# Six gate pairs per layer by seven block products instead of eight

### Which function is being tuned?

```python
proj = x @ w_in + b_in            # x [576, 1024]; r_a and r_b are 1024 columns each
...
y_a = y_a.reshape(b, t, W_A) * jax.nn.silu(g_a)
y_b = y_b.reshape(b, t, W_B) * jax.nn.silu(g_b)
merged = jax.nn.sigmoid(r_a) * (y_a @ w_pa) + jax.nn.sigmoid(r_b) * (y_b @ w_pb)
x = layer_norm(ALPHA * x + merged @ w_out, ln_g, ln_b)
```

### What does the change do?

Round J = 0 stays. For J = 1 to 3 a gate pair (units 2J and 2J+1 of RA, or of RB) is a 2 x 2 block product: weights A11 and A21 are the first contraction half of both units (as A[unit][half]: A11, A12 of unit 0, A21, A22 of unit 1), tokens in halves B11, B12, B21, B22. Seven block products, each 4 slices x 3 matmuls of 288 columns, replace eight. Their left sides are A11, S2, A12, S1, S4, S3, A22 with four weight sums S made by VectorE per pair; their right sides are x or one of four token sums t1 to t4, made once per layer by VectorE (14 steps of 128 x 1152) and split by ScalarE and VectorE. The sums in the result are formed by VectorE from PSUM (`combine`, 7 steps of 288 per pair), one by accumulation in PSUM. Weights from here on go in quarters of 128x512 in four slots: one operation of ScalarE, one of GpSimd, 12 matmuls (24 for a PR or WO quarter). Steps 0 to 3 of the token sums stand behind the last gate products, steps 4 to 11 between the products of y with its gate and the last two low parts of y. PR 1 has PSUM banks of its own; in later rounds banks are handed out in a ring of eight. The token and weight sums take space of other tiles, so `bias_near` is loaded again in each layer, and x is brought back from DRAM later than before. `scale_and_shift_x` moves behind the last merge.

```diff
+SUMS = ("A21+A22", "S1-A11", "A12-S2", "A11-A21")
+ST_LEFT = ("A11", "S2", "A12", "S1", "S4", "S3", "A22")
+ST_BANK = (0, 1, 0, 2, 3, 4, 5)
+TOKEN_SUM_AT = {13: (0,), 14: (1, 2), 15: (3,)}
...
+                def quarter_product(Q, out, moving, go_on=False):
+
+                    pe.wait_ge(s_qlo_w, L * NQ + Q + 1)
+                    _, hi, lo = quarter_views(Q)
+                    bh, bl = moving
+                    for k in range(4):
+                        for i, (a, b) in enumerate(((hi, bh), (hi, bl), (lo, bh))):
+                            last = mm(out, a[:, k, :], b[:, k, :], start=(k == 0 and i == 0 and not go_on),
+                                      stop=(k == 3 and i == 2), skip_group_check=True)
+                    return last
+
+                def pair_products(kind, J):
+
+                    for i in range(7):
+                        if i == 2:
+                            pe.wait_ge(s_st, L * 7 * N_PAIR + 7 * pair_of(kind, J) + 1)
+                        else:
+                            bank_free(kind, J, ST_BANK[i])
+                        if J == 1 and kind == "RA" and i == 1:
+                            pe.wait_ge(s_tf, L * 14 + 11)
+                        if J == 1 and kind == "RA" and i == 6:
+                            pe.wait_ge(s_tf, L * 14 + 14)
+                        quarter_product(QAT[(kind, J, i)], ps[:, tail_bank(kind, J, ST_BANK[i]), 0:HALF], ST_RIGHT[i],
+                                        i == 2).then_inc(s_qdone, 1)
...
+                for J in range(1, 4):
+                    pair_products("RA", J)
+                    pair_products("RB", J)
+                    merge_products(2 * J)
+                    merge_products(2 * J + 1)
...
+                    src, hi, _ = quarter_views(Q)
+                    act_f(hi, src, ACT.Copy).then_inc(s_qhi_w, 1)
...
+                    if n == 1:
+                        act.wait_ge(s_gate, L * 8 + 8)
+                        token_sum_hi(t1_hi[:, :, :], t1[:, :, :], 3)
+                        token_sum_hi(t3_hi[:, :, :], t3, 6)
+                        token_sum_hi(t2_hi[:, :, :], t24, 8)
...
+                def token_sums_late():
+
+                    token_sum_step(6, t24, b22[0], t1[:, :, :], ALU.subtract)
+                    token_sum_step(7, t24, t24, b22[1], ALU.add)
+                    dve.wait_ge(s_th, L * 4 + 1)
+                    token_sum_step(8, t1_lo[:, :, :], t1[:, :, :], t1_hi[:, :, :].bitcast(f32), ALU.subtract)
+                    dve.wait_ge(s_th, L * 4 + 2)
+                    token_sum_step(9, t3_lo[:, :, :], t3, t3_hi[:, :, :].bitcast(f32), ALU.subtract)
+                    dve.wait_ge(s_th, L * 4 + 3)
+                    token_sum_step(10, t2_lo[:, :, :], t24, t2_hi[:, :, :].bitcast(f32), ALU.subtract)
+                    token_sum_step(11, t24, b21[0], t24, ALU.subtract)
...
                     for n in HALVES_AT[p - 1]:
                         gate_half(n)
+                        for step in TOKEN_SUM_AT.get(n, ()):
+                            token_sum_early(step)
...
+                token_sum_early(4)
+                token_sum_early(5)
+                token_sums_late()
                 for n, i in enumerate(Y_ORDER[6:]):
                     dve.wait_ge(s_yhi, L * 8 + 7 + n)
                     v.tensor_tensor(late_y_lo[:, i, :], qy[:, y_row(i), :], late_y_hi[:, i, :].bitcast(f32),
                                     ALU.subtract).then_inc(s_ylo_v, 1)
+                token_sum_step(12, t24, t24, b21[1], ALU.add)
...
+                for J in range(1, 4):
+                    combine("RA", J, (0,))
+                    weight_sums("RB", J, (0,))
+                    combine("RA", J, (1,))
+                    weight_sums("RB", J, (1,))
+                    combine("RA", J, (2,))
+                    combine("RB", J, (0, 1, 2))
+                    merge(2 * J)
+                    if J < 3:
+                        weight_sums("RA", J + 1, (0, 1))
+                    merge(2 * J + 1)
+                if L == 0:
+                    scale_and_shift_x()
...
+                def quarter_rest(Q):
+
+                    pool.wait_ge(s_qhi_w, L * NQ + Q + 1)
+                    src, hi, lo = quarter_views(Q)
+                    g.tensor_tensor(lo, src, hi.bitcast(f32), ALU.subtract).then_inc(s_qlo_w, 1)
```

More of the change, by code:

```diff
@@ L70, in arrived_at @@
     return sum(DMAS[n] for n in range(c % 2, c + 1, 2))
+T0 = U[("RA", 2)]
 GROUP = []
-for _k, _m in UNITS[:N_WO]:
+for _k, _m in UNITS[:T0]:
     GROUP.append(GROUP[-1] + (2 if UNITS[len(GROUP) - 1][0] == "PR" else 1) if GROUP else 0)
@@ L78, with pair_of, quarter_of_pair, tail_bank @@
 assert NG % 2 == 0
+SUMS = ("A21+A22", "S1-A11", "A12-S2", "A11-A21")
+ST_LEFT = ("A11", "S2", "A12", "S1", "S4", "S3", "A22")
+ST_BANK = (0, 1, 0, 2, 3, 4, 5)
+QUARTERS = []
+for _J in range(1, 4):
+    QUARTERS += [(k, _J, i) for k in ("RA", "RB") for i in range(7)]
+    QUARTERS += [("PR", m, i) for m in (2 * _J, 2 * _J + 1) for i in range(2)]
+Q_WO = len(QUARTERS)
+QUARTERS += [("WO", q, i) for q in range(4) for i in range(2)]
+NQ = len(QUARTERS)
+N_USED = NQ - 2
+QAT = {x: n for n, x in enumerate(QUARTERS)}
+N_PAIR = 6
+TOKEN_SUM_AT = {13: (0,), 14: (1, 2), 15: (3,)}
+def pair_of(kind, J):
+    return 2 * (J - 1) + (kind == "RB")
+def quarter_of_pair(P):
+    return QAT[(("RA", "RB")[P % 2], P // 2 + 1, 0)]
+BANK_USES = []
+for _J in range(1, 4):
+    BANK_USES += [(k, _J, i) for k in ("RA", "RB") for i in range(6)]
+    BANK_USES += [("PR", m, 2 * i + h) for m in (2 * _J, 2 * _J + 1) for i in range(2) for h in range(2)]
+BANK_AT = {x: n for n, x in enumerate(BANK_USES)}
+def tail_bank(kind, n, i):
+    return BANK_AT[(kind, n, i)] % 8
+def quarters_through(c):
+    kind, n, _ = CHUNKS[c]
+    return QAT[(kind, n, 6)] + 1 if kind in ("RA", "RB") else QAT[(kind, 2 * n + 1, 1)] + 1
 def groups_through(u):
@@ L402, in unit_views, with weight_sum, weight_block, quarter_views @@
             return src, dst[0], dst[1]
+        t3 = stage[:, :, :].rearrange("p a n -> p (a n)")[:, 0:4 * HALF].rearrange("p (k n) -> p k n", k=4)
+        t24 = x_nat[:, :, :].rearrange("p a n -> p (a n)")[:, 12 * HALF:16 * HALF].rearrange("p (k n) -> p k n", k=4)
+        def weight_sum(i):
+            return w_sums[:, i, :, :]
+        def weight_block(J, kind, name):
+            k8 = raw[CHUNK_OF[U[(kind, 2 * J)]] % 2][:, :].rearrange("p (k c) -> p k c", k=8)
+            unit, half = int(name[1]) - 1, int(name[2]) - 1
+            return k8[:, 4 * half:4 * half + 4, 128 * unit:128 * unit + 128]
+        def quarter_views(Q):
+            kind, n, i = QUARTERS[Q]
+            cols = slice(512 * (Q % 2), 512 * (Q % 2) + 512)
+            hi, lo = (x[Q % 4 // 2][:, cols] for x in (w_hi, w_lo))
+            if kind == "WO":
+                c = CHUNK_OF[N_WO + n]
+                return raw[c % 2][:, :].rearrange("p (k c) -> p k c", k=4)[:, 2 * (n % 2) + i, :], hi, lo
+            hi, lo = (x.rearrange("p (k c) -> p k c", k=4) for x in (hi, lo))
+            if kind == "PR":
+                k8 = raw[CHUNK_OF[U[("PR", n)]] % 2][:, :].rearrange("p (k c) -> p k c", k=8)
+                return k8[:, 4 * i:4 * i + 4, 128 * (n % 2):128 * (n % 2) + 128], hi, lo
+            name = ST_LEFT[i]
+            src = weight_sum(int(name[1]) - 1) if name[0] == "S" else weight_block(n, kind, name)
+            return src, hi, lo
         def sig_slot(kind, m):
@@ L543, in wait_evacuated @@
                     if g >= 2:
-                        u = max(n for n in range(N_WO) if GROUP[n] <= g - 2)
+                        u = max(n for n in range(T0) if GROUP[n] <= g - 2)
                         if UNITS[u][0] == "PR":
@@ L573, in dense @@
                             mv = [(late_y_hi[:, 4 * i + k, :], late_y_lo[:, 4 * i + k, :]) for k in range(4)]
-                            product(GROUP[u] + i, st[4 * i:4 * i + 4], mv, 128)
+                            product(GROUP[u] + i, st[4 * i:4 * i + 4], mv, 128, 4 * m + 2 * i)
                         return
@@ L899, in _, with bank_free @@
                 stick_values(NP - 1)
-                for u in range(N_G + A_UNITS, N_WO):
+                for u in range(N_G + A_UNITS, T0):
                     dense(u)
+                def bank_free(kind, n, i):
+                    at = BANK_AT[(kind, n, i)]
+                    if at < 8:
+                        pe.wait_ge(s_mul, L * 16 + at // 2 + 1)
+                        return
+                    kind, n, i = BANK_USES[at - 8]
+                    if kind == "PR":
+                        pe.wait_ge(s_mul, L * 16 + 2 * n + i // 2 + 1)
+                    elif i == 0:
+                        pe.wait_ge(s_c11, L * N_PAIR + pair_of(kind, n) + 1)
+                    else:
+                        pe.wait_ge(s_st, L * 7 * N_PAIR + 7 * pair_of(kind, n) + (0, 2, 6, 4, 5, 7)[i])
@@ new lines, in merge_products @@
+                def merge_products(m):
+                    for i in range(2):
```

(181 more changed lines are left out.)

116 lines of the change are left out of this document (84 added, 32 removed).

### What does the profiler show before the change?

The page is one execution under the profiler, slowest core; times in us unless marked ns, Lnnn a source line. Parts: engine busy times, 40 slices in busy tenths (PEclk is TensorE's granted clock), DMA queues, the critical chain, the costliest instruction groups (busy, mean ns, idle before and its releaser), DMA issues.

```text
span 1027.5 us, 18418 instructions
## 1 busy us (share of the span) xinstructions
PE 997.2 (97%) x7368; PEld 909.4 (89%) x7368; DVE 615.5 (60%) x1213; ACT 485.3 (47%) x836; POOL 520.6 (51%) x454
## 2 busy tenths in 40 slices
PE   6999999999999999999999999899999999999996
PEld 5889997778899999997888999777889999999875
DVE  8389998879944210541755899988898420110147
ACT  6574336659947222223135533565888632222320
POOL 2526556535657544656334465545466474544540
PEclk9999999999999999999999999999999999999999
DMA  7621542111112325223342133301111222332312
GB/s 225 199 77 59 168 147 87 43 42 42 42 42 83 123 83 185 83 83 122 94 174 91 44 94 128 128 1 43 42 42 42 83 83 82 129 138 83 118 46 93
DMA packets 70121, 95.45 MB, mean 93 GB/s; under 512 B 4482, under 2 KB 61300, under 8 KB 69396
## 3 DMA queue, kind: packets, MB, share of 16 engines
q1 hardware_dynamic: 66084, 82.69, 24.8%
q0 software_dynamic: 3776, 11.50, 3.2%
q10 hardware_dynamic: 176, 0.07, 0.0%
HBM read 81.04 MB, written 14.79 MB: 93 GB/s over the span
## 4 chain that ended last, share of the span: by engine, by line
PE 82%; DVE 12%; ACT 2%; issue 2%; POOL 1%; DMA 0%; DVEq 0%; ACTq 0%; POOLq 0%
PE ps L558 37%; PE ps L912 11%; PE ps L865 10%; PE ps L780 4%; DVE attn L1512 3%; DVE top L1509 3%; PE ps L582 2%; PE ps L801 2%; PE ps L759 2%; PE ps L840 2%; PE ps L819 2%; DVE attn L1485 2%; PE ps L741 2%; PE ps L606 2%; PE ps L682 1%
## 5 line engine op out<-in xcount | busy, mean ns | idle before, releaser
L1752 POOL TENSOR_TENSOR w_lo<-raw,w_hi 128x512 fp32r<-128x512 f32 x115 | 155.3, 1351 | 365.5 <-ACT w_hi L963 365.3
L558 PE MATMUL ps<-xT_hi,w_hi 128*128 128x288 f32 x864 | 256.1, 296 | 0.0
L558 PE MATMUL ps<-xT_hi,w_lo 128*128 128x288 f32 x864 | 254.5, 295 | 0.0
L558 PE MATMUL ps<-xT_lo,w_hi 128*128 128x288 f32 x864 | 254.4, 294 | 0.0
L963 ACT ACTIVATE w_hi<-raw 128x1024 fp32r<-128x1024 f32 (+1 forms) x116 | 121.4, 1047 | 109.9 <-PE ps L558 71.2
L558 PEld LDWEIGHTS ps<-xT_hi,w_hi 128*128 128x128 f32 x864 | 162.1, 188 | 1.2 <-issue 0.6
L558 PEld LDWEIGHTS ps<-xT_lo,w_hi 128*128 128x128 f32 x864 | 162.1, 188 | 0.0
L558 PEld LDWEIGHTS ps<-xT_hi,w_lo 128*128 128x128 f32 x864 | 162.0, 188 | 0.0
L1753 POOL TENSOR_TENSOR w_lo<-raw,w_hi 128x512 fp32r<-128x512 f32 x115 | 157.3, 1368 | 0.0
L1712 DVE TENSOR_TENSOR qy<-qy,ps 128x576 f32<-128x576 f32 x32 | 24.1, 754 | 204.0 <-PE ps L558 204.0
L1071 ACT ACTIVATE qy<-ps,bias 128x576 f32<-128x576 f32 x33 | 24.5, 743 | 126.5 <-PE ps L558 126.4
(11 more groups left out here) (228 smaller groups left out, 2359.9 us busy)
## 6 DMA issues: line engine op xcount, KB each, us to landing
raw<-in_w_in SPq DMA_DIRECT2D x44, 1024.0 KB, 5.1
raw<-in_w_out SPq DMA_DIRECT2D x8, 1024.0 KB, 5.1
x_kept<-x_nat SPq DMA_DIRECT2D x2, 2560.0 KB, 11.0
x_nat<-x_kept SPq DMA_DIRECT2D x2, 2560.0 KB, 11.3
raw<-in_w_proj_a SPq DMA_DIRECT2D x8, 512.0 KB, 3.6
raw<-in_w_proj_b SPq DMA_DIRECT2D x8, 512.0 KB, 4.6
x_nat<-in_x_prompt SPq DMA_DIRECT2D x4, 512.0 KB, 5.3
out<-stage POOLq DMA_DIRECT2D x8, 256.0 KB, 4.9
```

The source lines that it names most:

```text
L558: last = mm(out, a, b[:, HALF * half:HALF * (half + 1)], start=(k == 0 and i == 0), stop=(k == n - 1 and i == 2))
L1752: g.tensor_tensor(lo[:, 0:half, :], src[:, 0:half, :], hi[:, 0:half, :].bitcast(f32), ALU.subtract)
```

### How long did it take before?

| what | value |
|---|---|
| time, median of 3 runs (lowest to highest) | 1030.76 us (1030.44 to 1030.78) |
| the profiled execution's own time / its span | 1029.3 us / 1027.5 us |
| TensorE busy, matmuls | 997.2 us (97%), 7368 |
| VectorE busy | 615.5 us (60%) |
| ScalarE busy | 485.3 us (47%) |
| GpSimd busy | 520.6 us (51%) |
| granted TensorE clock, share of full speed | 0.998 |
| share of the closing chain: PE / DVE | 82% / 12% |

### What did the forecast say?

TensorE was taken to bound the kernel, busy throughout both windows after the gates. 1030.8 - 18.9 (saved matmuls) + 7.2 (token-sum stalls) + 1.5 (pair stalls) = 1020.6 us; predicted 1020.5 us, range 1012 to 1028.

### Did it help?

Slower: a run takes 0.53% more time than it did.

The changed kernel takes 1035.97 us (median of 4 runs, 1034.98 to 1036.12) against 1030.6 us for the kernel before: ratio 1.0053, 95% interval 1.0039 to 1.0066. It is 5.4 us slower, with 144 matmuls less.

The account below looks back on a forecast made before the run.

Parts of the forecast that it names:

- The saving, 144 matmuls at 0.1316 us: In the twelve gate pairs on TensorE, 84 matmuls per pair replace 96, all on the path: 18.9 us less.
- The stall for the token sums: Before each first projection product, eight 2.0 us VectorE sums delay y's low parts; TensorE waits 3.6 us per layer, 7.2 in all.
- The allowance for the gate pairs in block products: In the pairs GpSimd comes close to its limit making quarters' low parts, slowed by weight sums: 1.5 us for stalls.
- The projection products let GpSimd catch up: After two pairs, projection products need a low part only every 3.2 us, so GpSimd catches up.
- The early sums in VectorE's idle time: The four early token sums fall in VectorE's idle time; the forecast sum has no term for them.
- The named way to slower: Contention lifts quarters' low parts to 1.8 us; GpSimd limits the pairs' 84 quarters, 17.6 us more, about 1036; slower: 0.08.

### Why was the prediction wrong?

The prediction was 1020.5 us (1012 to 1028), faster; the kernel takes 1035.97 us, 5.4 us slower than before. The main cause: the new token sums on VectorE read both inputs from SBUF, just where GpSimd makes the low parts of the last ordinary gate weights and of y, and the two engines then take turns, one whole instruction at a time. Both run late, and the first projection product, which needs work of both, starts 8.3 us later in each layer. That makes round 0, the four gate units and two projection units that the change left as they were, 8.4 us longer per layer, 16.8 us in all. With the sums narrowed to eight elements and everything else kept the kernel takes 1016.39 us; with only one operand of eight of them taken from PSUM, same number, order and width, it takes 1019.51 us; and eight such sums put alone into the old kernel bring that one to 1046.54 us.

- **The saving, 144 matmuls at 0.1316 us, 18.9 us: right.** Pairs that nothing holds up went from 12.72 to 11.15 us, 1.57 us each, 18.8 us for twelve.
- **The stall for the token sums, 3.6 us per layer and 7.2 us in all: far too small, and the failed step.** It put eight sums of 2.0 us on VectorE ahead of the last two low parts of y, and let the first projection product wait for these. That path is the one which the trace shows: the chain that ended last runs over VectorE alone, from 322.2 us until the product starts. The price was wrong. A sum took 2.24 to 2.48 us, against 1.35 when GpSimd is idle, so the eight took 19.4 us and not 16; the two low parts took 3.6 us and not 3.1; the products ahead of them ended 0.5 us late. That is 4.3 us more. The product could also have started 0.3 us earlier than was reckoned, and it started 0.15 us after its last input: together 8.3 us per layer and not 3.6.
- **What the collision does to GpSimd in round 0 was no term of the sum.** Its low parts of 128x512 went from 1.29 to 2.4 us, those of y from 1.4 to 2.5. TensorE waited for the weights of RB 0 (1.6 us) and of RB 1 (3.1 us), and the second wait was followed by matmuls at half the granted clock (0.50, 1.2 GHz), 1.4 us more. These delays are not added to the one above: they pass while y is being made, and 1.9 us of waiting for y were still left. But the weights of the first projection product were ready only at 344.5 us, beside 345.1 for y. An estimate from 344.5 us, less the 1.3 us by which this execution came to round 0 later, and the old start at 335.6: had VectorE been punctual and GpSimd as late as it was, the product would have started 7.6 us late instead of 8.3.
- **The allowance for the gate pairs in block products, 1.5 us: too small.** The six pairs (RA and RB of three rounds) took 70.4 us, and lost 70.4 - 6 x 11.13 = 3.6 us per layer, 7.2 in all. The first RA pair took 13.3 us and the other two 11.8. With token and weight sums narrowed they took 11.6 and 11.35, so 5.5 of the 7.2 us are sums as well. The projection products let GpSimd catch up as forecast: RB pairs stood at 11.15 us.
- **The early sums in VectorE's idle time: nearly right.** The products of y with the gate began on time, 2.2 us after the first RA matmul as before, but took 8.8 us instead of 8.3. With one operand of the eight later sums taken from PSUM they took 8.8 as well, and round 0 was 0.5 us longer than before; with all token sums narrow they took 8.3, and round 0 lost nothing.
- **The named way to slower, 1036 us, gave the time but not the reason; that it comes so near is luck.** It made GpSimd the limit of all 84 weight quarters of the pairs, with low parts of 1.8 us (by its own terms 84 x 0.22 = 18.5 us, and 1037.6 us). They took 1.34 us from raw weights and 1.55 from sums, and GpSimd was 83% busy in the pairs, not full. Two thirds of the loss lie ahead of the first pair.

Sum by what was measured: -18.9 + 16.8 + 7.2 = +5.1 us, beside 5.4 measured.

A nearer price stood in the trace of the kernel before. The prediction took the price of a sum from four products of 128x576 made between 316.4 and 320.4 us, where GpSimd was idle from 317.7 to 320.2, and read GpSimd's operations at up to 2.0 us from one of their two lines. The groups between 430 and 445 us, where VectorE is busy without a break with additions of 128x1024 from SBUF, show more on both sides (count, busy, mean ns):

```profile
L1696 DVE TENSOR_TENSOR x_nat<-x_nat,stage 128x1024 f32<-128x1024 f32 x4 | 9.1, 2340 | 0.0
...
L1753 POOL TENSOR_TENSOR w_lo<-raw,w_hi 128x512 fp32r<-128x512 f32 x3 | 6.8, 2262 | 0.0
```

At 2.4 us a sum, as the new ones took, the prediction's own working gives a stall of 6.8 us per layer and 1027.0 us in all, an estimate; the other 9 us are the rest of round 0 and the pairs.

The Trainium skill, page "SBUF — State Buffer", section "Who interferes with whom", says: "A DVE instruction with two SBUF inputs contends with a GpSimd instruction that reads SBUF", and that one with at most one SBUF input, outside the two-port modes, does not. The traces agree: 2.4 us with two SBUF inputs, 1.35 us with one and the other from PSUM. The same page, section "SBUF: two separate sides", calls the pair of ports an exclusive lock held for a whole instruction. That too is what the trace shows, by the eight-element operation that took 1.23 us and more beside GpSimd and 0.17 us without it.

Left open: no run held up only one of the two engines, so how much each adds to the late first projection product is worked out and not shown. The share of the early, the late and the last token sum in the 1.2 us that the first RA pair gains when they are narrow, and the 0.2 to 0.5 us that the RA pairs lose with all sums narrow, were not taken apart.

### What carries over to other kernels?

Before work of two SBUF inputs is put on VectorE, read what GpSimd does in that stretch: if it is busy without a break there, price both engines' instructions at the sum of the two durations, nearly (1.35 + 1.29 us gave 2.4), and look in the old trace for a stretch in which the two already meet. Carry both delays to the product that needs them, and take the later one: other waits of TensorE that pass in the meantime are not added. A tiny VectorE operation takes as long as the GpSimd operation beside it, but here it cost GpSimd nothing; so ask of each engine how long the other's instructions are. One operand in PSUM, or a stretch in which GpSimd rests, keeps the two apart.

### What was not expected of the hardware?

- A VectorE operation of eight elements took 1.23 to 1.36 us next to a busy GpSimd, against 0.17 us alone, and GpSimd's 128x512 stayed at 1.29 us in that run. The small operation does not slow GpSimd; it pays for GpSimd's.
- The two engines alternate evenly once both have work waiting: with eight sums alone in the old kernel 2.43 us per sum and 2.4 us per low part of weights, for 19.5 us on end.
- After a wait of 3.1 us TensorE's granted clock was 0.50 (1.2 GHz) for the matmuls that followed, in this kernel and in the old one with eight sums. In the second layer of this kernel, after 3.1 us as well, matmuls started 0.13 us apart once more, and 0.24 us apart only from 1 us after they had resumed. After the wait of 1.6 us ten microseconds earlier they ran at full clock, 0.13 us apart.
